# Neighbourhood attention by head pairs, and the delta net's transposes on VectorE

## The edit

In the attention the steps go through two heads by turns (h, h+1 for the same queries); the scores of such a pair are issued together, window part of both heads, then context part of both, two steps ahead of their use. VectorE's order in a step becomes maximum, next step's bias, last step's scaling; ScalarE's becomes exponential, next step's context copy, copy of the transposed probabilities. There are four probability tiles in place of three, and the bias comes in four loads for each head.

In the delta net the transposes of the levels 2 to 32 leave TensorE and ScalarE: VectorE transposes XT in blocks of 32 by 32. The masked triangles move from VectorE to GpSimd. The matmul kq and its product move from ahead of the levels into them; w is no longer formed: a new matmul ks, k times the state, runs in level 4, VectorE folds it into vb in level 8, and v is then one product in place of two.

```diff
+    NA_WORK = [(2 * p + e, j) for p in range(4) for j in range(4) for e in range(2)]
 # na_pe
+            for g, r, ap in both:
+                kw = kT[r, h // 2, :].rearrange("p (r c) -> p r c", c=64)[:, :, w0:w0 + NA_SPAN]
+                pe.mm(ap[:, 0:256].rearrange("p (r c) -> p r c", c=NA_SPAN), qT[r, h // 2, j * P:(j + 1) * P], kw)
+            for g, r, ap in both:
+                pe.mm(ap[:, 256:512], qT[r, h // 2, j * P:(j + 1) * P],
+                      self.na_kc[r, h // 2, :]).then_inc(*done("psum_full", ("na_scores", g, j)))
...
+            if 2 <= n < len(work) + 2:
+                values(*work[n - 2], n - 2)
+            if n % 2 == 0 and n + 2 < len(work):
+                scores(*work[n + 2])
+            if n >= 3:
+                outputs(*work[n - 3], n - 3)
 # na_dve
+                maximum(*work[n], n)
...
+                biased(*work[n + 1], n + 1)
...
+                normalise(*work[n - 1], n - 1)
 # na_act
+                exponents(*work[n], n)
...
+                context_scores(*work[n + 1], n + 1)
...
+                values(*work[n - 2], n - 2)
 # dn_pe
-            if qt is not None:
-                four(("dn_kq", i), lambda h, o: pe.mm(o, kt[:, h, :], qt[:, h, :]))
...
-                halves(("dn_x", i, s), lambda r, c, o: pe.mm(o, XT[r, c], ident[r, r]))
...
                 halves(("dn_u", i, s), lambda r, c, o: pe.mm(o, ct[r, c], X[r, c]))
+                if s == 2 and qt is not None:
+                    four(("dn_kq", i), lambda h, o: pe.mm(o, kt[:, h, :], qt[:, h, :]))
+                if s == 4:
+                    pe.wait_ge(*(on("dve_drain", ("dn_s", (d, n - 1))) if n else on("dn_state0")))
+                    four(("dn_ks", i), lambda h, o: pe.mm(o, kt[:, h, :], S_[d][:, h, :]))
...
-            four(("dn_w", i), lambda h, o: pe.mm(o, w["kb"][:, h, :], w["XT"][:, h, :]))
...
-                pe.mm(o, w["XT"][:, h, :], w["vb"][:, h, :], True, False)
-                last = pe.mm(o, w["wT"][:, h, :], S_[d][:, h, :], False, True)
+            four(("dn_v", i), lambda h, o: pe.mm(o, w["XT"][:, h, :], w["vb"][:, h, :]))
 # dn_dve
-                v.tt(c4(tmp.at(("dn_ct", i, s))[:, 0:256]), c4(lt), m4(f"lev{d}_{s}"), ALU.mult).then_inc(*done("dn_ct", i, s))
+                if s == 4 and qt:
+                    v.wait_ge(*on("psum_full", ("dn_kq", i)))
+                    v.tt(fl(w["aq"]), self.bank(("dn_kq", i)), fl(w["lt"]), ALU.mult).then_inc(*done("dve_drain", ("dn_kq", i)))
+                if s == 8:
...
+                    for h in range(4):
+                        v.stt(w["vb"][:, h, :], self.bank(use)[:, h * P:(h + 1) * P], c[:, 2, h:h + 1], w["vb"][:, h, :], ALU.mult, ALU.add)
...
+                v.tt(XT, XT, self.bank(use)[:, 0:256], ALU.subtract).then_inc(*done("dve_drain", use))
+                if s < 32:
+                    v.wait_ge(*on("dve_drain", use))
+                    v.transpose(X, XT).then_inc(*done("dn_x", i, 2 * s))
 # dn_act
-                a.act(X[r, :], self.bank(use)[r, 0:256], ACT.Copy).then_inc(*done("act_drain", use))
...
-            a.act(fl(w["wT"]), self.bank(use), ACT.Copy).then_inc(*done("act_drain", use))
 # dn_pool
-            g.tt(w["kb"], self.ktok[:, t, :, :], bc(w["cols"][:, 2, :]), ALU.mult).then_inc(*done("dn_kb", i))
+                g.tt(c4(tmp.at(("dn_ct", i, s))[:, 0:256]), c4(lt), m4(f"lev{d}_{s}", 64), ALU.mult).then_inc(*done("dn_ct", i, s))
```

More of the change, by code:

```diff
@@ L356, in memset, with transpose @@
         return self.issue(lambda e: e.memset(out, value))
+    def transpose(self, out, in_):
+        return self.issue(lambda e: e.transpose(out, in_))
     def dma(self, out, in_):
@@ L1749, in layout_even @@
             self.na_bias = self.sbs("na_bias_sb", 2, [P, 4, 8 * NA_SPAN], F32, s1)
-            self.na_probs = Ring(self.sbs("na_probs", 3, [P, S], F32, s1))
+            self.na_probs = Ring(self.sbs("na_probs", 4, [P, S], F32, s1))
             self.na_pT = Ring(self.sbs("na_probs_t", 2, [P, 4, P], F32, s1))
@@ L2085, in na_sp @@
         self.behind_barrier(sp, "context")
-        for h in range(8):
+        for h, j in self.NA_WORK:
             if h >= 2:
[L2088 to L2101, removed]
+                sp.wait_ge(*on("na_biased", h - 2, j))
+            sp.dma(self.na_bias[h % 2][:, j, :], self.dram["na_bias"][h][:, j, :]).then_inc(*self.ev.landed(f"na_bias_in{h % 2}_{j}", h))
+    NA_WORK = [(2 * p + e, j) for p in range(4) for j in range(4) for e in range(2)]
     def na_pe(self, pe):
@@ L2111, in na_pe, with scores @@
                     self.tokens_pe(pe, ("na_vwin", t - 8, half), self.gath[:, 2 * half:2 * half + 2, :].rearrange("p j k -> p (j k)"), 4)
[L2113 to L2117, removed]
-            w0 = NA_START[j]
[L2119 to L2122, removed]
+        def scores(h, j):
+            pe.wait_ge(*on("act_drain", "e_na11"))
+            both = [(g, slice(64 * (g % 2), 64 * (g % 2) + 64), self.psum(pe, ("na_scores", g, j))) for g in (h, h + 1)]
+            w0 = NA_START[j]
+            for g, r, ap in both:
[4 more added lines that the diff above has]
+                      self.na_kc[r, h // 2, :]).then_inc(*done("psum_full", ("na_scores", g, j)))
         def values(h, j, n):
             pe.wait_ge(*on("na_prob", n))
-            self.tokens_pe(pe, ("na_pt", h, j), self.na_probs.tiles[n % 3], 4)
+            self.tokens_pe(pe, ("na_pt", h, j), self.na_probs.tiles[n % 4], 4)
         def outputs(h, j, n):
@@ L2141, in outputs @@
                 last.then_inc(*done("na_pt_used", n))
-        self.na_steps(scores, lambda *_: None, values, outputs)
+        work = self.NA_WORK
+        scores(*work[0])
+        for n in range(len(work) + 3):
+            if 2 <= n < len(work) + 2:
[4 more added lines that the diff above has]
+                outputs(*work[n - 3], n - 3)
     def na_dve(self, v):
@@ L2148, in na_dve, with biased, maximum @@
             self.lo_upto(v, f"e_na{t}")
-        def scores(h, j, n):
+        def biased(h, j, n):
             use = ("na_scores", h, j)
-            p, s, bt = self.na_probs.tiles[n % 3], self.na_stat.tiles[n % 4], self.na_bias[h % 2]
+            p, bt = self.na_probs.tiles[n % 4], self.na_bias[h % 2]
             v.wait_ge(*on("psum_full", use))
-            v.wait_ge(*on(f"na_bias_in{h % 2}", h))
-            if n >= 3:
-                v.wait_ge(*on("psum_full", ("na_pt", *divmod(n - 3, 4))))
+            v.wait_ge(*on(f"na_bias_in{h % 2}_{j}", h))
+            if n >= 4:
+                v.wait_ge(*on("psum_full", ("na_pt", *self.NA_WORK[n - 4])))
             v.tt(p[:, 0:256], self.bank(use)[:, 0:256], bt[:, j, :], ALU.add).then_inc(*done("na_biased", h, j))
-            v.wait_ge(*on("act_drain", use))
+        def maximum(h, j, n):
+            p, s = self.na_probs.tiles[n % 4], self.na_stat.tiles[n % 4]
+            v.wait_ge(*on("act_drain", ("na_scores", h, j)))
             v.wait_ge(*on("na_biased", h, j))
@@ L2164, in normalise @@
         def normalise(h, j, n):
-            p, s = self.na_probs.tiles[n % 3], self.na_stat.tiles[n % 4]
+            p, s = self.na_probs.tiles[n % 4], self.na_stat.tiles[n % 4]
             v.wait_ge(*on("na_exp", n))
@@ L2169, in normalise @@
             v.ts(p[:, :], p[:, :], s[:, 3:4], None, ALU.mult).then_inc(*done("na_prob", n))
-        self.na_steps(scores, normalise, lambda *_: None, lambda *_: None)
+        work = self.NA_WORK
+        biased(*work[0], 0)
+        for n in range(len(work) + 1):
+            if n < len(work):
+                maximum(*work[n], n)
+            if n + 1 < len(work):
+                biased(*work[n + 1], n + 1)
+            if n >= 1:
+                normalise(*work[n - 1], n - 1)
     def na_act(self, a):
@@ L2195, in na_act, with context_scores, exponents @@
                     self.tokens_act(a, ("na_vwin", t - 8, half), 4, self.vwin[:, 4 * half:4 * half + 4, (t - 8) * P:(t - 7) * P])
-        def scores(h, j, n):
+        def context_scores(h, j, n):
             use = ("na_scores", h, j)
-            p, s = self.na_probs.tiles[n % 3], self.na_stat.tiles[n % 4]
             a.wait_ge(*on("na_biased", h, j))
-            a.act(p[:, 256:512], self.bank(use)[:, 256:512], ACT.Copy).then_inc(*done("act_drain", use))
+            a.act(self.na_probs.tiles[n % 4][:, 256:512], self.bank(use)[:, 256:512], ACT.Copy).then_inc(*done("act_drain", use))
+        def exponents(h, j, n):
+            p, s = self.na_probs.tiles[n % 4], self.na_stat.tiles[n % 4]
             a.wait_ge(*on("na_max", n))
@@ L2219, in outputs @@
                       self.banks[1].rearrange("p (j r c) -> p r j c", j=4, r=8), ACT.Copy).then_inc(*done("act_drain", use))
-        self.na_steps(scores, lambda *_: None, values, outputs)
+        work = self.NA_WORK
+        context_scores(*work[0], 0)
+        for n in range(len(work) + 3):
+            if n < len(work):
+                exponents(*work[n], n)
+            if n + 1 < len(work):
+                context_scores(*work[n + 1], n + 1)
```

(135 more changed lines are left out.)

## The computation

```python
# neighbourhood attention: 8 heads of width 64; each query sees 8 x 16 window keys and 256 context keys
s_win = einsum('bqhd,brqkhd->bhqrk', qr, kw) + bias
s_ctx = einsum('bqhd,bkhd->bhqk', qr, kc)
p = softmax(concat([s_win, s_ctx]))
out = p_win @ vw + p_ctx @ vc

# gated delta net, 4 heads of width 128, in both directions, chunk by chunk with a carried state s
lmat = where(strict, (k * beta) @ k.T * decay, 0)
sol = triangular_solve(lmat, [v * beta, k * beta * exp(gc)], unit_diagonal=True)   # -> u, w
v_new = u - w @ s
o = (q * exp(gc)) @ s + (q @ k.T * decay) @ v_new
s = s * exp(glast) + (k * exp(glast - gc)).T @ v_new
```

## Baseline

| what | value |
|---|---|
| time, median of 3 | 3401.57 us |
| profiled execution | 3411.1 us, its span 3409.3 us |
| granted TensorE clock, mean | 0.956 |
| busy in the span: PE, PEld, DVE, ACT, POOL | 3138.5, 2469.9, 1850.6, 1175.7, 222.6 us |
| 2366 to 2463 us, attention: PE, DVE, ACT, POOL busy | 91.75, 58.21, 57.27, 0.00 of 97 us |
| 2644 to 2690 us, one delta-net tile of each direction: PE, DVE, ACT, POOL busy | 42.40, 19.52, 17.64, 11.38 of 46 us |
| granted clock in those two stretches | 0.93 and 0.96 |

### Profiler output for the unedited kernel

How to read it: one execution, slowest core, us unless ns; L and a number is a source line. 1 busy time by engine, 2 the same in 40 slices (tenths; PEclk the granted TensorE clock), 3 DMA queues, 4 the chain that set the end, 5 groups by cost and what they waited for, 6 DMA issues and landing times.

```text
span 3409.3 us, 40555 instructions
## 1 busy us (share of the span) xinstructions
PE 3138.5 (92%) x16806; PEld 2469.9 (72%) x16806; DVE 1850.6 (54%) x2620; ACT 1175.7 (34%) x1803; POOL 222.6 (7%) x195
## 2 busy tenths in 40 slices
PE   7999998899999899999888999979988888978996
PEld 5787866678777588886456888777656887767774
DVE  5645566455554443443756757352654444458874
ACT  4323334333333222223443222243544323333332
POOL 2000100100010100000100000100001221000001
PEclk9999998999999999999889999999988999989998
DMA  3333322232333123232003545232110000323321
GB/s 131 118 114 107 105 82 69 82 124 89 116 112 116 56 87 99 87 105 90 1 31 130 180 160 184 88 131 69 53 50 20 2 2 2 111 99 119 119 96 74
DMA packets 87038, 307.59 MB, mean 90 GB/s; under 512 B 8743, under 2 KB 22567, under 8 KB 84680
## 3 DMA queue, kind: packets, MB, share of 16 engines
q1 hardware_dynamic: 86856, 305.01, 26.3%
HBM read 290.29 MB, written 14.68 MB: 89 GB/s over the span
## 4 chain that ended last, share of the span: by engine, by line
PE 79%; DVE 13%; ACT 5%; issue 2%; POOL 0%; DMA 0%; DVEq 0%; POOLq 0%; ACTq 0%; SPq 0%
PE bank L324 78%; DVE w_lo L333 2%; PE bank L327 1%; DVE x_tiles L333 1%; DVE hy_U L333 1%; ACT w_hi L330 1%; DVE a_hy_root L347 1%; DVE rstd L347 1%; ACT L330 1%; DVE rms L347 0%; DVE hy_T L333 0%; DVE hy_x L341 0%; DVE a_hy_taps L333 0%; DVE hy_q_lo L333 0%; DVE x_tiles L341 0%
## 5 line engine op out<-in xcount | busy, mean ns | idle before, releaser
L324 PE MATMUL bank<-h_lo,w_hi 128*128 128x512 f32 x2504 | 1026.5, 410 | 108.4 <-DVE w_lo L333 80.0
L324 PE MATMUL bank<-h_hi,w_hi 128*128 128x512 f32 x2504 | 1006.9, 402 | 0.0
L324 PE MATMUL bank<-h_hi,w_lo 128*128 128x512 f32 x2504 | 1006.2, 402 | 0.0
L333 DVE TENSOR_TENSOR w_lo<-w_raw,w_hi 128x1024 fp32r<-128x1024 f32 (+1 forms) x426 | 554.1, 1309 | 243.8 <-ACT w_hi L330 235.6
L324 PEld LDWEIGHTS bank<-h_lo,w_hi 128*128 128x128 f32 x2504 | 481.3, 192 | 278.6 <-issue 102.7
L324 PEld LDWEIGHTS bank<-h_hi,w_lo 128*128 128x128 f32 x2504 | 480.2, 192 | 118.2
L324 PEld LDWEIGHTS bank<-h_hi,w_hi 128*128 128x128 f32 x2504 | 481.2, 192 | 114.3 <-issue 3.4
L330 ACT ACTIVATE w_hi<-w_raw 128x1024 fp32r<-128x1024 f32 (+1 forms) x426 | 458.8, 1093 | 213.9 <-PE bank L324 143.5
L333 DVE TENSOR_TENSOR tmp<-bank,rstd 128x512 f32<-128x512 f32 x96 | 66.2, 690 | 312.5 <-PE bank L324 312.5
L333 POOL TENSOR_TENSOR rms<-rms,square 128x512 f32<-128x512 f32 x63 | 86.9, 1379 | 1677.0 <-ACT square L330 1676.3
L330 ACT ACTIVATE x_tiles<-bank 128x256 f32<-128x256 f32 (+2 forms) x204 | 90.9, 446 | 204.8 <-PE bank L324 200.6
(11 more groups left out here) (380 smaller groups left out, 4247.5 us busy)
## 6 DMA issues: line engine op xcount, KB each, us to landing
w_raw<-in_ffn_gate SPq DMA_DIRECT2D x88, 512.0 KB, 4.3
w_raw<-in_ffn_up SPq DMA_DIRECT2D x88, 512.0 KB, 3.4
w_raw<-in_ffn_down SPq DMA_DIRECT2D x64, 704.0 KB, 4.1
w_raw<-in_dft_f SPq DMA_DIRECT2D x24, 512.0 KB, 3.4
w_raw<-in_e_mod SPq DMA_DIRECT2D x24, 512.0 KB, 3.6
w_raw<-in_o_mod SPq DMA_DIRECT2D x24, 512.0 KB, 3.5
w_raw<-in_e_na SPq DMA_DIRECT2D x20, 512.0 KB, 3.2
w_raw<-in_e_dn SPq DMA_DIRECT2D x20, 512.0 KB, 3.3
```

The lines of the kernel that those rows point to most:

```text
L324: return self.issue(lambda e: e.matmul(out, lhs, rhs, start=start, stop=stop, **kw))
L333: return self.issue(lambda e: e.tensor_tensor(out, a, b, op))
```

## Expected

The prediction took TensorE and the hand-overs behind it to bound both stages. Savings of 9 us in the attention and 32 us in the delta net, 41 us off 3401.6, gave 3361 us, range 3338 to 3388 us.

## On the chip

The edit saved 1.3% of the run time.

The kernel after takes 3358.77 us (median of 4 runs, 3351.67 to 3359.82), the one before 3400.34 us in the same comparison. The ratio is 0.9872, 95% interval 0.9851 to 0.9892: 41.6 us or 1.28% faster. The forecast was 3361 us, so the total came out as forecast; its split between the two stages did not.

The account below looks back on a forecast made before the run.

Parts of the forecast that it names:

- its split between the two stages: Whole kernel: 9 us saved in the attention and 32 us in the delta net, 41 us in sum.
- 0.3 us a step, 9 us in all: Attention: saving from the new order, on steps of 2.66 us, 32 of which fill some 88 us.
- a floor of 2.3 us a step: Attention: exponential, its sum, context copy, maximum and negation stay in turn, with hand-overs about 2.3 us.
- whether the paired matmuls overlap: Attention, TensorE: pairing heads may or may not overlap their 64-row matmuls; no size given.
- 5.3 us for each of six tile pairs, 32 us: Delta net: net saving after kq, ks and their products come back inside the levels.
- ahead of the levels, VectorE in the chain: Delta net before the levels: kq leaves TensorE, 1.8 us, and VectorE loses about 1.4 us of 7 us.
- behind the levels, to the next pair: Delta net after the levels: w and half of v leave, 3.6 us, and one eviction, 0.4 us.
- The block transpose was estimated at 0.43 us: Delta net levels, VectorE: a transpose takes the same 0.43 us as the subtraction, for both directions in turn.
- a plain level was forecast at 3.1: Delta net: one level for both directions goes from 3.52 to about 3.1 us.
- 2.1 us saved and 4 us put in: Delta net: five shorter levels save 2.1 us; kq, ks and their VectorE products add some 4 us.
- kq's 1.8 us of TensorE and VectorE's 1.4 us: Delta net ahead of the levels: both savings counted together, for each of 6 tile pairs.
- TensorE's records at 0.113 us: Delta net behind the levels: 32 records leave at 0.113 us each, 3.6 us.

## Review

### Why the prediction was right in its total and wrong in its parts

The main cause of the 41.6 us is twofold, about half each: with the attention's part alone the kernel took 3382.1 us. In the attention, score matmuls of two heads that sit on different 64-row halves of TensorE now run at the same time: four of them take 1.06 us. With the pairs made of one head, all else kept, four took 1.92 us, the stage went from 66.6 back to 84.1 us (13 us of it in the pace of the steps, most of the rest in the clock) and the kernel from 3358.8 to 3379.5. In the delta net, the transposes by blocks on VectorE free TensorE; with them back on TensorE, all else kept, the stage went from 266.5 to 289.6 us and the kernel to 3382.4, and nothing of the delta net's gain was left.

The forecast gave the attention 0.3 us a step, 9 us in all; it was 22.2. It derived a floor of 2.3 us a step from VectorE and ScalarE, and left open whether the paired matmuls overlap, which put the overlap at nothing. That step of the forecast failed: a step of the attention fell from 2.66 to 2.14 us, 16 us over 31 steps. TensorE's own work was the limit, 1.06 of scores in 2.66 us, and halving that term is the 0.5 us. The Trainium skill, page "TensorEngine Tiling (Array Packing)", section "Key Properties", says that different tiles can execute weight loads and matmuls in parallel; the 1.06 against 1.92 us agrees with it, for float32 matmuls of 64 rows by 128 columns. The floor of 2.3 was also a little high: with VectorE's new order two exponentials stood 2.02 us apart (starts at 2400.83 and 2402.85) where TensorE did not hold them.

The new order of VectorE is not idle, though. With the old one and the pairs kept, the stage took 78.7 us, since VectorE waited 0.71 us a step for the context copy and set 2.51 us. Order without overlap gave 84.1, overlap without order 78.7, both 66.6, neither 88.8: 4.7 and 10.1 us apart, 22.2 together. In the steady pace of a step, which leaves the clock out, the four are 2.56, 2.51, 2.14 and 2.66 us. Two limits lay side by side, TensorE's and VectorE's, and moving one alone only uncovers the other.

Some 5 to 6 us of the attention's 22 are clock, by estimate: the 16 us of the steps leave 6, and the granted clock over the stage was 0.93 of 93 us before and 0.98 of 70 us after, 6.5 against 1.4 us lost. In every one of the eight kernels the clock falls to 0.50 at the start of the stage, right behind a wait of TensorE: it was busy 0.89 of the 4.0 us before in the kernel before, 0.02 of 4.3 us in the kernel after, 0.08 of 3.1 us with pairs of one head. What differs is how long it stays there: 3.4 us in the six kernels with paired heads, 13.7 us before and 17.1 us with pairs of one head. Lines of before, one head, after over the same 20 us (length, busy time of PE, PEld, DVE, ACT, POOL, clock):

```profile
2371.00:2391.00 20.00, 19.12 (x76) 13.45 (x76) 10.16 (x30) 9.08 (x22) 0.00 (x0) 0.66 0.08 27
```

```profile
2371.00:2391.00 20.00, 20.00 (x86) 14.69 (x85) 9.96 (x29) 9.27 (x24) 0.00 (x0) 0.65 0.11 34
```

```profile
2371.00:2391.00 20.00, 19.90 (x149) 14.89 (x149) 16.02 (x47) 15.19 (x38) 0.00 (x0) 0.98 0.19 61
```

Why the clock stays low so much longer in the two kernels without paired heads, though TensorE is shown busy all the while, was not found: it is seen in two of two and absent in six of six, no more.

The forecast gave the delta net 5.3 us for each of six tile pairs, 32 us; it was 21.0. Measured from VectorE's second subtraction from the identity in a pair to the same one in the next, the five steps took 41.6, 45.4, 52.7, 49.3 and 50.2 us before, and 40.5, 41.6, 45.1, 46.3 and 45.1 us after. The first two pairs have no queries, so there is no kq (k times the queries) in them. Over the last three steps, pairs with queries, 15.8 us were gained, 5.3 a pair as forecast; over the first two 4.9 us, where the forecast had 10.6; and over the rest, one pair's worth at both ends, 0.3 us, where it had 5.3. The mean of the three pairs with queries, in us and rounded part by part:

| part | before | after | measured | forecast |
|---|---|---|---|---|
| ahead of the levels, VectorE in the chain | 7.3 | 6.9 | -0.4 | -3.2 |
| levels 2 to 32 | 19.4 | 19.1 | -0.4 | +1.9 |
| level 64 | 3.6 | 4.1 | +0.5 | 0 |
| behind the levels, to the next pair | 20.4 | 15.4 | -4.9 | -4.0 |
| sum | 50.7 | 45.5 | -5.3 | -5.3 |

So even where the sum is right its terms are not. The block transpose was estimated at 0.43 us and measured 0.445; a plain level was forecast at 3.1 and measured 2.93. These two steps stood. For the levels as a whole the forecast had 2.1 us saved and 4 us put in. In one pair (from 2743.1 us before, from 2705.4 us after) the first level took 5.3 us before, at a clock of 0.55, and the others 3.5; after, levels that carry only their own work would by estimate take four times 2.93 and once 1.95 (no transpose follows the last), 5.8 us less. Levels 2, 4 and 8 take 14.5 us with kq, ks (k times the state) and their products, in place of 8.8, 5.7 us more. It comes to nothing.

The step of the forecast that failed in the delta net is the one ahead of the levels: it took off kq's 1.8 us of TensorE and VectorE's 1.4 us together, in all six pairs. Measured were 0.4 us in pairs with queries, and in the two without queries, where there is no kq to move, the part grew from 5.4 to 6.9 us: by estimate 20 us less than forecast over six pairs, half of which the other parts made up. Before, TensorE ran the second kq (one pair, from 2744.66) while VectorE held the chain, and then waited 4.7 us for VectorE; what TensorE loses there shortens nothing. And VectorE did not lose 1.4 us: the transpose came in, with 0.445 us in each direction, and its subtraction from the identity went from 0.425 to 0.827 us on average, for it now runs beside GpSimd's first triangle. The timeline after:

```profile
2706.80 0.96 POOL L333 TENSOR_TENSOR tmp<-x_tiles,dn_consts 128x256 f32<-128x256 f32 x1 [3.10 <-DVE x_tiles L333]
2707.22 0.83 DVE L333 TENSOR_TENSOR x_tiles<-dn_consts,x_tiles 128x256 f32<-128x256 f32 x1
2708.08 0.45 DVE L360 STREAM_TRANSPOSE x_tiles<-x_tiles 128x256 f32<-128x256 f32 x1
```

Before, it was the product one step earlier that met a GpSimd instruction and took 1.30 us:

```profile
2748.36 1.26 POOL L333 TENSOR_TENSOR dn_aq<-dn_aq,dn_consts 128x512 f32<-128x512 f32 x1
2748.61 1.30 DVE L333 TENSOR_TENSOR x_tiles<-x_tiles,dn_consts 128x256 f32<-128x256 f32 x1
2749.94 0.42 DVE L333 TENSOR_TENSOR x_tiles<-dn_consts,x_tiles 128x256 f32<-128x256 f32 x1
```

so the clash has moved rather than come. The two operations together take 1.25 us on average after and 1.14 before.

The forecast did not ask about the clock; it priced TensorE's records at 0.113 us throughout. That does not explain the missing 11 us, since the kernel before pays for the clock as well: 0.92 over its delta net of 287.5 us, 0.91 over the 266.5 us after, by estimate some 23 and 24 us lost. It only falls in other places. In the pair named above, the kernel after runs at 0.63 for 4.6 us at the first levels and again at 0.64 for 4.7 us right behind the levels, where the kernel before had 1.00; but one pair earlier the kernel before ran at 0.50 for 6.6 us behind its levels and the kernel after at 1.00; single pairs gained from 3.0 to 7.6 us. Over the first two of the five steps the clock was 0.95 before and 0.88 after, by estimate 4 and 10 us lost, over the last three 0.90 and 0.94, 15 and 8 us: so the pairs without queries gained less by it, and of the 5.3 us a pair with queries some 2 are clock, which the forecast did not have. What the clock costs the kernel after was shown apart: with identity matmuls put into TensorE's waits it stayed at 0.99, and the stage fell from 266.5 to 254.7 us (from 263.8 in two other runs of the same delta net), the ratio from 0.9872 to 0.9843. That is a gain of 9 to 12 us that the kernel after leaves, not a term that the forecast lost.

The gain is not one of parts either. Block transposes alone took 7.0 us off the stage; the rest alone (kq and ks in the levels, no w, triangles on GpSimd) gained nothing (2.4 us more, within what a stage of unchanged code varies by); both took off about 21. Moved work is only free once the transposes have left gaps on TensorE, and a plain level took 2.93 us with the triangles on GpSimd and 3.26 with them on VectorE.

The total came right by luck: 13 us more in the attention (the overlap that was not counted, and its clock) and 11 us less in the delta net (savings ahead of the levels that the chain does not give, counted in all six pairs) cancel.

### What to carry to other kernels

Where two engines' limits lie within some tenths of a microsecond, cost a change to both at once: either half alone brought 5 or 10 us of 22 in the attention, and 7 or nothing of 21 in the delta net. Float32 matmuls with 64 contraction rows are worth issuing in alternation between the two halves of the partitions, as 1.06 against 1.92 us for four shows. Take one repeated unit at several places before multiplying it: single tile pairs gained from 3.0 to 7.6 us, and those without queries lost 1.5 us ahead of the levels. Where TensorE waits here and there, read the granted clock: 27 matmuls a tile pair that nobody reads gave 9 to 12 us back.

### What the runs showed of the hardware that was not expected

VectorE products and subtractions with both inputs in SBUF were held while GpSimd ran. A product of 128x4 elements took 0.15 us alone, and beside the first of two GpSimd instructions:

```profile
2701.09 2.61 POOL L333 TENSOR_TENSOR square<-dn_q,x_tiles 128x512 f32<-128x512 f32 x2 [1.79 <-ACT x_tiles L330]
2701.13 1.25 DVE L341 SCALAR_TENSOR_TENSOR dn_cols<-dn_gates,dn_cols 128x4 f32<-128x4 f32 x1
```

It took 1.25 us, until the first GpSimd instruction (1.27 us) was over. Subtractions that read a PSUM bank were not stretched (0.411 us on average over 60, some of them beside GpSimd's triangles), nor were the block transposes (0.445 to 0.447 over 60). The Trainium skill, page "GPSIMD Engine Reference", section "1. Specifications", says that GpSimd shares its SBUF interfaces with VectorE and contends with VectorE instructions that have two SBUF inputs or run in a 2-port mode; these rows agree.

The granted clock does not fall only behind one long wait. In the delta net after, TensorE was busy 16.16 of the 20.1 us from 2716.9 to 2737.0, its waits 0.2 to 1.2 us long and spread over several levels; over these 20 us the clock was 1.00, and over the next 3.3 us, with TensorE busy throughout, 0.50. And it does not always come back as fast: in the attention TensorE was busy for 13.6 us on end at 0.50 before, and for 17.0 us with pairs of one head, where the kernel after needed 3.4 us.
